# Other start addresses for the weights' halves, the normalised activations and the mixed activations

**Trace summary.** The page is one execution under the profiler, slowest core; times in us unless marked ns, Lnnn a source line. Parts: engine busy times, 40 slices in busy tenths (PEclk is TensorE's granted clock), DMA queues, the critical chain, the costliest instruction groups (busy, mean ns, idle before and its releaser), DMA issues. The chain is left out here.

```text
span 3369.3 us, 73004 instructions
## 1 busy us (share of the span) xinstructions
PE 3324.0 (99%) x27834; PEld 3280.7 (97%) x27834; DVE 2177.4 (65%) x3568; ACT 1706.8 (51%) x2788; POOL 300.0 (9%) x314
## 2 busy tenths in 40 slices
PE   8999999999999999999999999999999999999999
PEld 7999999999999999899999999999899999999999
DVE  7667666656656666677656665665767765666665
ACT  5555644434434455655544554444655554554443
POOL 1010100000000025011002200001001100210000
PEclk9999999999999999999999999999999999999999
DMA  5234455555555554344455545554444445445554
GB/s 191 105 112 147 176 184 188 188 186 187 189 185 187 187 187 163 135 163 160 159 199 184 183 161 190 188 198 175 146 152 162 154 172 208 177 163 188 187 206 162
DMA packets 90622, 584.18 MB, mean 173 GB/s; under 512 B 10480, under 2 KB 11120, under 8 KB 28400
## 3 DMA queue, kind: packets, MB, share of 16 engines
q1 hardware_dynamic: 88992, 577.47, 47.8%
q0 software_dynamic: 1488, 4.72, 0.4%
HBM read 580.05 MB, written 2.10 MB: 173 GB/s over the span
## 5 line engine op out<-in xcount | busy, mean ns | idle before, releaser
L172 DVE TENSOR_TENSOR w_lo<-raw,w_hi 128x768 fp32r<-128x768 f32 (+5 forms) x1202 | 1371.2, 1152 | 418.7 <-ACT w_hi L161 411.7
L191 PE MATMUL bank<-h,w_hi 128*128 128x256 f32 x5216 | 1475.7, 283 | 19.0 <-DVE w_lo L172 12.5
L192 PE MATMUL bank<-h,w_hi 128*128 128x256 f32 x5216 | 1458.3, 280 | 0.0
L193 PE MATMUL bank<-h,w_lo 128*128 128x256 f32 x5216 | 1458.1, 280 | 0.0
L161 ACT ACTIVATE w_hi<-raw 128x768 fp32r<-128x768 f32 (+4 forms) x1190 | 1095.2, 968 | 617.7 <-PE bank L193 544.6
L191 PEld LDWEIGHTS bank<-h,w_hi 128*128 128x128 f32 x5216 | 983.1, 188 | 26.1 <-DVE w_lo L172 10.9
L192 PEld LDWEIGHTS bank<-h,w_hi 128*128 128x128 f32 x5216 | 983.3, 189 | 2.9 <-issue 1.9
L193 PEld LDWEIGHTS bank<-h,w_lo 128*128 128x128 f32 x5216 | 983.0, 188 | 0.0
L191 PE MATMUL bank<-mixed,w_hi 128*128 128x256 f32 x2272 | 634.5, 279 | 0.7 <-DVE w_lo L172 0.7
L192 PE MATMUL bank<-mixed,w_hi 128*128 128x256 f32 x2272 | 633.9, 279 | 0.0
L193 PE MATMUL bank<-mixed,w_lo 128*128 128x256 f32 x2272 | 633.9, 279 | 0.0
(11 more groups left out here) (405 smaller groups left out, 3279.1 us busy)
## 6 DMA issues: line engine op xcount, KB each, us to landing
raw<-in_w SPq DMA_DIRECT2D x485, 1024.0 KB, 4.8
raw<-in_w_br SPq DMA_DIRECT2D x96, 512.0 KB, 3.9
raw<-in_w_uq SPq DMA_DIRECT2D x8, 768.0 KB, 4.4
raw<-in_w_ukv SPq DMA_DIRECT2D x8, 512.0 KB, 3.4
bias_t<-in_bias POOLq DMA_DIRECT2D x16, 192.0 KB, 4.2
x<-in_x SPq DMA_DIRECT2D x4, 512.0 KB, 8.4
raw<-in_w_kr SPq DMA_DIRECT2D x4, 512.0 KB, 3.2
out_x<-x SPq DMA_DIRECT2D x3, 512.0 KB, 7.4
```

The lines of the kernel that those rows point to most:

```text
L172: dve.tensor_tensor(w_lo[:, b % 2, c], raw[:, b, c], w_hi[:, b % 2, c].bitcast(F32), ALU.subtract).then_inc(S["lo_done"], 1)
L191: pe.matmul(o, w_hi[:, b % 2, c], a_hi, start=start and k == t0, stop=False)
L192: pe.matmul(o, w_hi[:, b % 2, c], a_lo, start=False, stop=False)
L193: last = pe.matmul(o, w_lo[:, b % 2, c], a_hi, start=False, stop=stop and k == t0 + nt - 1)
```

**Timings so far.**

- time, median of 3 runs: 3374.11 us (3372.32 to 3380.14)
- the profiled execution: time, span: 3371.0 us, 3369.3 us
- TensorE: matmuls, busy: 27834, 3324.0 us (99%)
- TensorE: weight loads, busy: 27834, 3280.7 us (97%)
- VectorE busy, ScalarE busy, GpSimd busy: 65%, 51%, 9%
- mean granted TensorE clock: 0.998 of full speed
- transfers: mean 173 GB/s

**Computes.**

```python
def first_block(x, ...):
    h = rmsnorm(x, norm1_w)
    proj = h @ w_in                                  # 2048 x 5132
    ...                                              # three mixers
    x = x + mixed @ w_out                            # 2048 x 2048
    return rmsnorm(x + conv_ffn(rmsnorm(x, norm2_w), ffn_up, ffn_conv_w, ffn_down), final_norm_w)

def conv_ffn(h, w_up, conv_w, w_down):
    gate, val = jnp.split(h @ w_up, 2, axis=-1)      # 2048 x 12288
    gate = causal_dwconv(gate, conv_w)
    return (jax.nn.gelu(gate) * val) @ w_down        # 6144 x 2048

def _hybrid_layer(x, ...):                           # twice
    h = _rmsnorm(x, g_pre)
    u = h @ w_in                                     # 2048 x 16192
    ...                                              # three attentions, gates
    y = gates[:, :, 0] * (branches[0] @ w_branch[0])
    for n in range(1, N_BRANCH):
        y = y + gates[:, :, n] * (branches[n] @ w_branch[n])
    return y @ w_out
```

**Modification.** Two unused tensors are added and one grows from 32 to 48 bytes. The weights' halves and `x` then begin 32 bytes past a multiple of 64, `h` 16 and `mixed` 48. `shared` and all tensors declared behind it lie 80 bytes further on, so 16 bytes further modulo 64. `raw` stays. No instruction is added or taken away.

```diff
         raw = sb("raw", [4, UNIT])
+        w_offset = sb("w_offset", 8)
         w_hi = sb("w_hi", [2, UNIT], F32R)
         w_lo = sb("w_lo", [2, UNIT], F32R)
         x = sb("x", [KT, SEQ])
-        h_offset = sb("h_offset", 8)
+        h_offset = sb("h_offset", 12)
         h = sb("h", [KT, 2 * SEQ], F32R)
+        mixed_offset = sb("mixed_offset", 8)
         mixed = sb("mixed", [KT, 2 * SEQ], F32R)
         shared = sb("shared", 3 * P)
```

**After the run.** Slower: a run takes 0.78% more time than it did.

The changed kernel takes 3403.85 us (median of 5 runs, 3403.28 to 3404.97). The kernel before, timed beside it, takes 3380.14 us (5 runs, 3372.32 to 3384.64). The ratio is 1.0078, with a 95% interval of 1.0065 to 1.0092: slower by 0.8%. The forecast was 3362 us and faster.

The account below looks back on a forecast made before the run. The prediction took TensorE, busy 99% of the span, to bound the kernel. One clock period (0.42 ns) less for each of 27,834 matmuls, 11.6 us, taken from 3374.1 gave about 3362 us, range 3325 to 3412.

Parts of the forecast that it names:

- TensorE bounds the kernel: Whole kernel: TensorE is busy 99% of the span, and the change acts on all of it.
- The lever is the 10 ns: Common matmuls: a step takes 116.7 ns against 106.7 ns for 256 columns; the excess of about 10 ns isn't fixed.
- The rival by which the excess is a fixed cost: Each weight load: fixed excess, the slower form owing its 1.7 ns to its outputs; time stays near 3374 us; chance 0.22.
- The streams start 16 bytes from the weights: Matmul operands: the change puts streamed h and mixed 16 bytes from the stationary weights instead of 32.
- A new spacing interleaves better: All 27,834 matmuls: streams interleave better with loads, one period (0.42 ns) less each, 11.6 us; faster, chance 0.42.
- The strongest way to the other side: About 24,500 common-form matmuls: stationary start at 32 costs 1.7 ns more each, 42 us, giving 3416 us; slower, chance 0.36.

**Why the time rose where the prediction had it fall.**

The main cause is the distance in each partition between the stationary and the streamed operand of a matmul. The change moved `h` from 32 to 64 bytes past the weights (modulo 512) and `mixed` from 32 to 96, and the time from one matmul's start to the next rose by 0.84 ns for the 17,232 that stream `h` (14.5 us) and by 3.26 ns for the 7,295 that stream `mixed` (23.8 us). It fell by 3.55 ns for the 1,536 whose stationary operand is `h` (5.5 us). The sum, 32.8 us, is nearly all of the growth of the span between the two profiled executions, 33.6 us (the medians, 3380.1 and 3403.9 us, are 24 us apart; the profiled executions took 3371.0 and 3404.5 us). With `mixed` alone moved back by 32 bytes, to a distance of 64, the kernel took 3388.4 us. With the weights' halves alone moved back, which puts `h` at a distance of 96, the step of `h` rose from 117.6 to 119.9 ns and the kernel took 3433.7 us. Moving weights, `h` and `mixed` together, so that the addresses change and the distances don't, left the time at that of the kernel before (3381.0 us, ratio 1.0001, 0.9989 to 1.0013), while moving the weights (and `x`) alone by the same 32 bytes, to a distance of 0, cost 2% (3445.5 us). The writes of ScalarE and VectorE into the halves aren't the cause: in that last kernel the step of `h` was 119.9 ns with and without such a write under way.

Point by point:

- **TensorE bounds the kernel, and nothing else matters to the change.** Right. TensorE's busy time grew by 34.6 us and the span by 33.6; the largest group's waits went from 19.0 to 17.5 us. VectorE's busy time went from 2177.4 to 2180.6 us, off the path.
- **The lever is the 10 ns by which a step (116.7 ns) exceeds 256 periods of the clock (106.7 ns), and it isn't fixed.** Right. Mean steps from 114.8 to 120.0 ns were measured with the same matmuls and weight loads on TensorE, 27,834 of each. The rival by which the excess is a fixed cost, and the time stays, is refuted by this.
- **The streams start 16 bytes from the weights.** Wrong, and this is the first step that failed. It was taken from the words of the change. The small tensor of 48 bytes made the next one begin 64 bytes on, so `h` came to lie 64 bytes from the weights and `mixed` 96, where both had lain at 32. The addresses of the built program tell it.
- **A new spacing interleaves better, by one period of 0.42 ns for each of 27,834 matmuls, 11.6 us less.** Wrong in sign and size, and it was a guess that no row carried. In its place the runs showed 0.84 ns more for `h`, 3.26 ns more for `mixed` and 3.55 ns less with `h` stationary, and nothing for the matmuls on other tensors. With the views that really give 16 and 48 bytes past a multiple of 64 the kernel took 3413.7 us, slower still. So the first failed step alone didn't turn the sign. Of the seven placings that were run, the change's among them, none was faster than the kernel before.
- **The strongest way to the other side: a stationary operand at 32 past a multiple of 64 costs every step 1.7 ns, 3416 us.** Its size came near the measured 3404 us and its reason was wrong. With the weights at 32 and all distances kept, the steps stayed near 117 ns. The slower step of the form with `h` stationary (118.3 ns) wasn't a property of the address at which its stationary operand begins either. With `h` moved from 32 to 0 and the distance kept it stayed at 118.3 ns; after the change, with `h` at 32 as before and the distance changed, the same form became the quickest (114.8 ns on the mean).
- **The range, 3325 to 3412 us.** It holds the measured 3403.9 us, but by luck: it reached so far up for the sake of the rival just named, whose reason was wrong.

The Trainium skill, "TensorE: Matmul & The Clock Gate", section "Step-by-step: what each phase is for", says that TensorE has two independent read ports for SBUF and that loading the next block's weights doesn't take read bandwidth from the running matmul. By that sentence alone the distance of the two operands would not matter, and these runs differ: the step of `h` went from 116.7 to 119.9 ns with nothing moved but the weights and `x`. The measurement decides. Whether a shared part of the memory or the order of the reads is behind it wasn't shown.

What stays open is the law by which the distance sets the cost. At 0, 32, 64, 96, 128 and 160 bytes the mean steps of streamed activations were 120, 117, 118, 120, 119 and 118 ns; at 48 and 80 they were 118.3 and 119.0. Why the form with `h` stationary costs 118.3 ns where the others cost 116.7, with the same two tensors 32 bytes apart, wasn't found either. Tensors other than the three were not moved one by one. A large loss by them is unlikely, as the steps that read the three account for 32.8 of 33.6 us.

**What to carry to other kernels.**

Where TensorE is busy nearly all the time with short matmuls, read its cost as the distance of two starts, for each pair of operands, not as a mean duration, and take the placing of tensors as a variable: here 32 bytes were worth up to 2%. What counted here is where two operands of one matmul lie against each other, so move them one at a time and check that a move meant for one pair doesn't spoil another. Read addresses from the built program: a tensor for padding shifts the next one by its size rounded up.

**What the runs showed of the hardware.**

- Matmuls of 128x128 by 256 columns, each with its own weight load, started every 114.8 to 120.0 ns on the mean, by kernel and pair of operands, at a granted clock of 0.997 to 0.999 of 2.4 GHz. Between these kernels TensorE's matmuls and loads are the same and only the places of their operands differ.
- The same pair of operands can run at one of two speeds. After the change 189 of 203 unbroken units of `h` (46 steps or more without a distance of 160 ns) took 117.7 to 117.9 ns a step and 14 took 113.3, these the same in their first twelve steps and in their last twelve. The kernel before has two speeds as well: 116.7 in 200 units and 117.8 in 3. Timeline of the kernel after, TensorE, of a unit of each kind:

```profile
1651.47 0.28 PE L193 MATMUL bank<-h,w_hi 128*128 128x256 f32 x1
...
1654.19 0.28 PE L193 MATMUL bank<-h,w_hi 128*128 128x256 f32 x1
...
1660.18 0.28 PE L193 MATMUL bank<-h,w_hi 128*128 128x256 f32 x1
...
1663.01 0.28 PE L193 MATMUL bank<-h,w_hi 128*128 128x256 f32 x1
```

The first pair is 24 steps apart and 2.72 us, 113.3 ns a step; the second is 24 steps and 2.83 us, 117.9 ns.

What chooses between the speeds was not found. If every step took 113.3 ns, the 24,500 matmuls that stream activations would need about 83 us less than at 116.7; this is an estimate from these rows, and no run had it.
